# Early second pick, last expert sums in PSUM, and another order of heads in a two-layer hybrid decoder step

## The diff under test

The pick of block 1 is made right after the plan of the expert stage, ahead of block 0's silu and of the table of all ranks, and block 1 is gathered right after block 0's gate product (a third pick of the first expert would get the same treatment, but the first expert has two blocks here). For the three blocks of the last set the gate of each slot is brought to slot order by a small product, ScalarE multiplies by it in its copy, the scatter products of the three blocks are summed in PSUM (two banks for each token tile), and VectorE adds one sum for each tile. In attention, the last stick-breaking head goes behind five softmax heads instead of two, and the places of heads and of the parts of the sample weights change.

```diff
--- before.py
+++ after.py
@@ -185,13 +185,13 @@
 UNITS = 4 * NU
 POSITIONS = 9
 HEAD_PLACES = {"score": [(0, 1), (0, 3), (0, 6), (0, 9), (0, 12), (1, 8), (1, 11), (2, 0)] +
-               [(2, 2), (2, 5), (2, 8), (2, 10), (2, 12), (3, 1), (3, 3), (3, 5)],
-               "weights": [(0, 1), (0, 3), (0, 6), (0, 9), (0, 12), (1, 8), (1, 11), (2, 1)] +
-               [(2, 3), (2, 6), (2, 9), (2, 11), (3, 0), (3, 2), (3, 4), (3, 6)],
-               "probs": [(0, 4), (0, 7), (0, 10), (1, 0), (1, 3), (1, 11), (2, 1), (2, 3)] +
-               [(2, 5), (2, 9), (2, 11), (3, 0), (3, 2), (3, 4), (3, 6), (3, 7)]}
+               [(2, 2), (2, 4), (2, 7), (2, 9), (2, 11), (3, 2), (3, 4), (3, 5)],
+               "weights": [None] * 7 + [(2, 1)] +
+               [(2, 3), (2, 5), (2, 8), (2, 10), (2, 12), (3, 3), (3, 5), (3, 6)],
+               "probs": [(0, 4), (0, 7), (0, 10), (1, 0), (1, 3), (1, 11), (2, 1), (2, 2)] +
+               [(2, 4), (2, 6), (2, 9), (2, 11), (3, 2), (3, 4), (3, 6), (3, 7)]}
 WEIGH_PLACES = {(0, 0): (1, 0), (0, 1): (1, 0), (0, 2): (1, 0), (0, 3): (1, 0),
-                (1, 0): (2, 1), (1, 1): (2, 3), (1, 2): (2, 7), (1, 3): (2, 8)}
+                (1, 0): (2, 1), (1, 1): (2, 3), (1, 2): (2, 5), (1, 3): (2, 6)}
 RMS_PLACE = (3, 9)
 OWN_BANKS = 7
 
@@ -208,9 +208,10 @@
             if turned is not None:
                 steps.append(("sum", turned))
                 turned = None
-            for kind in ("probs", "score", "weights"):
+            for kind in ("probs", "weights", "score"):
                 heads = [h for h, at in enumerate(HEAD_PLACES[kind]) if at == (phase, n)]
                 steps += [(kind, h) for h in heads]
+                steps += [("weights", h) for h in heads if kind == "score" and h < OWN_BANKS]
                 if kind == "probs" and heads:
                     turned = heads[0]
             steps += [("weigh", *x) for x, at in WEIGH_PLACES.items() if at == (phase, n)]
@@ -255,7 +256,7 @@
     assert at_step("sum", _n - 3) < at_step("score", _n) and at_step("weights", _n - 1) < at_step("score", _n)
 
 HEAD_ORDER = [(1, h) for h in range(HEADS)] + [(0, h) for h in range(HEADS)]
-HEAD_ORDER = HEAD_ORDER[0:7] + HEAD_ORDER[8:10] + HEAD_ORDER[7:8] + HEAD_ORDER[10:]
+HEAD_ORDER = HEAD_ORDER[0:7] + HEAD_ORDER[8:13] + HEAD_ORDER[7:8] + HEAD_ORDER[13:]
 UNITS_OF = {"key": 4, "probs": 1, "merge": 2}
 UNIT_AT, ATT_UNITS = {}, 0
 for _step in ORDER:
@@ -324,8 +325,21 @@
             ready = ready[1:] + fresh
             fresh, due = [], False
         if step[0] == "D" and MOE_STEPS[step[1]][2] == STAGES - 1:
-            fresh += [("scatter", step[2], t) for t in range(T)]
-    return out + ready + fresh
+            if MOE_STEPS[step[1]][0] != SETS[-1]:
+                fresh += [("scatter", step[2], t) for t in range(T)]
+    return with_sums(out + ready + fresh)
+
+
+LAST = [b for b, (pos, _) in enumerate(BLOCK_LIST) if pos in SETS[-1]]
+SUM_BANK = (4, 0, 6)
+
+
+def with_sums(steps):
+
+    ends = [n for n, x in enumerate(steps) if x[0] == "D" and x[2] in LAST and MOE_STEPS[x[1]][2] == STAGES - 1]
+    done = [steps[n][2] for n in ends]
+    sums = [[("sum", b, t) for t in ((0, 1, 2) if b == done[-1] else (0, 2, 1))] for b in done]
+    return steps[:ends[-1]] + sums[0] + steps[ends[-1]:] + sums[1] + sums[2]
 
 
 def in_turn(steps):
@@ -391,7 +405,7 @@
         picked[x] += [("pick", b)]
         fetched[y] += [("gather", b)]
         turned[z] += [("turn", b)]
-    steps = [("pick", early[0]), ("gather", early[0]), ("turn", early[0])]
+    steps = [("pick", early[0]), ("gather", early[0]), ("turn", early[0]), ("pick", early[1])]
     waiting = []
     for i, (what, at) in enumerate(PIECES):
         for x, b in enumerate(blocks_of(MOE_STEPS[at][1])):
@@ -401,9 +415,9 @@
             steps.append((what, at, b))
             steps += waiting
             waiting = [("T", at, b)] if what == "U" else []
-            if i == 0 and x == 0:
-                for y in early[1:]:
-                    steps += [("pick", y), ("gather", y), ("turn", y)]
+            if i == 0 and x + 1 < len(early):
+                steps += [("gather", early[x + 1]), ("turn", early[x + 1])]
+                steps += [("pick", y) for y in early[x + 2:x + 3]]
             if x == 0:
                 steps += picked[i]
         steps += fetched[i] + turned[i]
@@ -446,6 +460,7 @@
 Y_AT = {b: n for n, b in enumerate(FINISHED)}
 PICKED = [x[1] for x in MOE_ORDER if x[0] == "pick"]
 PICK_AT = {b: n for n, b in enumerate(PICKED)}
+assert PICKED[0:2] == blocks_of(0)[0:2] == [0, 1]
 WHICH = {b: 3 if pos in HALF else 2 if pos in some[1:] else k for some in SETS for pos in some for k, b in enumerate(blocks_of(pos))}
 
 
@@ -490,6 +505,7 @@
         sb_bias = sb("sb_bias", [P, LAYERS, HEADS])
         row_head = sb("row_head", [P, HEADS])
         sb_bias_rows = sb("sb_bias_rows", [P, LAYERS])
+        slot_gate = sb("slot_gate", [P, len(LAST)])
         stats = sb("stats", [P, 2, 8])
         norm = sb("norm", [P, T, 24])
         dstat = sb("dstat", [P, 4])
@@ -607,6 +623,7 @@
         logits_done, logits_copied, chosen_ready = sem("logits_done"), sem("logits_copied"), sem("chosen_ready")
         gate_exped, ranks_done, plan_ready = sem("gate_exponentials"), sem("ranks_done"), sem("plan_ready")
         pick_ready = sem("pick_ready")
+        summed, sums_added = sem("last_sums_done"), sem("last_sums_added")
         e_gu, e_exp, e_used, e_down = sem("expert_gate_up"), sem("expert_exp"), sem("expert_used"), sem("expert_down")
         pb_full, pb_act, y_copied, added = sem("pair_banks_full"), sem("pair_banks_copied"), sem("y_copied"), sem("scatter_added")
         o_pick, o_full, o_copied2, o_gu = sem("spill_pick"), sem("spill_banks_full"), sem("spill_copied"), sem("spill_gate_up")
@@ -1304,6 +1321,12 @@
                     last = pe.transpose(b[:, t * P:t * P + ROWS[t]], pick[0:ROWS[t], t, :], ident[0:ROWS[t], 0:ROWS[t]])
                 return last
 
+            def gates_of_slots(b, x):
+
+                for t in range(T):
+                    last = pe.matmul(b, pick[0:ROWS[t], t, :], gate_of[0:ROWS[t], t, x:x + 1], start=t == 0, stop=t == T - 1)
+                return last
+
             def turn_tiles(b, src, n):
 
                 for j in range(n):
@@ -1357,10 +1380,10 @@
                                              start=first and half == 0 and j == 0, stop=final and half == 1 and j == per - 1)
                 return last
 
-            def scatter_rows(b, pT, y, t, h):
+            def scatter_rows(b, pT, y, t, h, start=True, stop=True):
 
                 rows = slice(BT * h, BT * h + BT)
-                return pe.matmul(b[0:ROWS[t], :], pT[rows, t * P:t * P + ROWS[t]], y[rows, :], start=True, stop=True)
+                return pe.matmul(b[0:ROWS[t], :], pT[rows, t * P:t * P + ROWS[t]], y[rows, :], start=start, stop=stop)
 
             for step in MOE_ORDER:
                 if step[0] == "gather":
@@ -1370,7 +1393,10 @@
                         gather_half(pair_bank(u)).then_inc(pb_full, 1)
                     else:
                         gather_rows(pair_bank(u)).then_inc(pb_full, 1)
-                    turn_pick(pair_bank(u + 1)).then_inc(pb_full, 1)
+                    last = turn_pick(pair_bank(u + 1))
+                    if step[1] in LAST:
+                        last = gates_of_slots(pair_bank(u + 1)[:, CH - 1:CH], step[1])
+                    last.then_inc(pb_full, 1)
                 elif step[0] == "turn":
                     pe.wait_ge(pb_act, PB_ACT["gather", step[1]] + 1)
                     turn_tiles(pair_bank(PB_AT[step]), xstage, FPC // 2 if is_half(step[1]) else FPC).then_inc(pb_full, 1)
@@ -1411,8 +1437,24 @@
                     out = [pair_bank(u + h) for h in range(2)]
                     for h in range(2):
                         scatter_rows(out[h], pickT[PICK_PLACE[b]], y_sb[Y_AT[b] % 3], t, h).then_inc(pb_full, 1)
+                elif step[0] == "sum":
+                    _, b, t = step
+                    order = [x[1] for x in MOE_ORDER if x[0] == "sum" and x[2] == t]
+                    pe.wait_ge(y_copied, Y_AT[b] + 1)
+                    if b == order[0] and t == 0:
+                        pe.wait_ge(e_used, GU_ALL)
+                        pe.wait_ge(pb_act, PB_ACT_ALL)
+                        pe.wait_ge(added, ADD_ALL)
+                    elif b == order[0] and t == 1:
+                        pe.wait_ge(y_copied, max(Y_AT[x] for x in LAST if Y_BANK[x] in (0, 1)) + 1)
+                    for h in range(2):
+                        last = scatter_rows(bank(SUM_BANK[t] + h), pickT[PICK_PLACE[b]], y_sb[Y_AT[b] % 3], t, h,
+                                            b == order[0], b == order[-1])
+                    if b == order[-1]:
+                        last.then_inc(summed, 1)
 
             pe.wait_ge(plan_ready, 1)
+            pe.wait_ge(sums_added, T)
             pe.wait_ge(added, ADD_ALL)
             pe.wait_ge(pb_act, PB_ACT_ALL)
```

(22 more changed lines are left out.)

## The program it belongs to

```python
def stick_breaking(q, k, v, qpos, sb_bias):
    z = jnp.einsum('bqhd,bkhd->bhqk', q, k) * scale + sb_bias
    valid = kpos[None, :] < qpos[:, None]
    log_beta = jax.nn.log_sigmoid(z)
    log_keep = jnp.where(valid, jax.nn.log_sigmoid(-z), 0.0)
    later = lax.cumsum(log_keep, axis=3, reverse=True) - log_keep
    a = jnp.where(valid, jnp.exp(log_beta + later), 0.0)
    return jnp.einsum('bhqk,bkhd->bqhd', a, v)

def moe_swiglu(x, w_router, we_gate, we_up, we_down):
    top_val, top_idx = lax.top_k(x @ w_router, TOP_K)
    gates = jnp.sum(softmax(top_val)[..., None] * one_hot(top_idx, N_EXPERTS), axis=-2)
    out = jnp.zeros_like(x)
    for e in range(N_EXPERTS):
        out = out + gates[..., e:e + 1] * swiglu(x, we_gate[e], we_up[e], we_down[e])
    return out

# per layer
x = layer_norm(ALPHA * x + merge_groups(o_a, o_b, g_a, g_b, w_o))
x = layer_norm(ALPHA * x + ffn(x))
```

## Baseline

| | us |
|---|---|
| time, median of 3 | 1957.42 (1954.55 to 1966.08) |
| the profiled execution's own time | 1964.75 |
| its span in the trace | 1962.9 |
| PE busy | 1809.4 (92%) |
| DVE busy | 659.4 (34%) |
| ACT busy | 294.1 (15%) |

### Profiler output for the unedited kernel

The page is one execution under the profiler, slowest core; times in us unless marked ns, Lnnn a source line. Parts: engine busy times, 40 slices in busy tenths (PEclk is TensorE's granted clock), DMA queues, the critical chain, the costliest instruction groups (busy, mean ns, idle before and its releaser), DMA issues.

```text
span 1962.9 us, 24746 instructions
## 1 busy us (share of the span) xinstructions
PE 1809.4 (92%) x9976; PEld 860.8 (44%) x9976; DVE 659.4 (34%) x1059; ACT 294.1 (15%) x661; POOL 45.0 (2%) x88
## 2 busy tenths in 40 slices
PE   8998879999999998878799999899989999999993
PEld 4555435877534655433433333343333335233340
DVE  0155654433103155554513122215030402431324
ACT  0056331100000045422100000010000001000000
POOL 0020000000000020000000000000000000000000
PEclk9999989999999999988699999999999999999995
DMA  8397898899989197898259999999999999999950
GB/s 303 119 317 246 287 281 321 317 384 366 377 327 318 45 311 233 288 294 282 87 213 367 391 392 397 391 396 386 349 391 352 390 371 396 391 347 376 395 225 25
DMA packets 240566, 610.90 MB, mean 311 GB/s; under 512 B 13506, under 2 KB 16578, under 8 KB 237378
## 3 DMA queue, kind: packets, MB, share of 16 engines
q1 hardware_dynamic: 236482, 537.71, 76.1%
q0 software_dynamic: 3968, 71.57, 9.6%
HBM read 603.34 MB, written 72.74 MB: 344 GB/s over the span
## 4 chain that ended last, share of the span: by engine, by line
PE 80%; DVE 7%; DMA 7%; SPq 2%; ACT 2%; issue 2%; DVEq 0%; ACTq 0%
PE psum L1319 23%; PE psum L1356 11%; PE psum L1212 9%; PE psum L999 6%; PE psum L953 5%; PE psum L1243 4%; PE psum L1001 3%; PE psum L1180 3%; DMA ring<-in_we_gate 3%; PE psum L1079 2%; SPq L853 2%; PE psum L1363 2%; DMA ring<-in_we_down 2%; PE psum L1330 2%; DMA ring<-in_cache_swa_v 2%
## 5 line engine op out<-in xcount | busy, mean ns | idle before, releaser
L1319 PE MATMUL psum<-ring,kv_or_h 128*64 128x512 f32 (+1 forms) x2560 | 498.8, 546 | 13.7 <-DMA ring<-in_we_gate 10.7
L1319 PEld LDWEIGHTS psum<-ring,kv_or_h 128*64 128x64 f32 x2560 | 184.7, 138 | 313.2 <-issue 288.4
L1356 PE MATMUL psum<-ring,kv_or_h 128*64 128x512 f32 x1120 | 249.2, 598 | 6.9 <-DMA ring<-in_we_down 3.9
L1212 PE MATMUL psum<-xT,ring 128*128 128x288 f32 (+2 forms) x768 | 174.3, 391 | 0.7 <-ACT xT L1462 0.7
L1212 PEld LDWEIGHTS psum<-xT,ring 128*128 128x128 f32 x768 | 140.2, 195 | 34.5 <-ACT xT L1462 1.0
L953 PE MATMUL psum<-ident,ring 128*128 128x128 f32 x952 | 131.5, 284 | 22.9 <-ACT ring L1448 15.8
L1356 PEld LDWEIGHTS psum<-ring,kv_or_h 128*64 128x64 f32 x1120 | 80.0, 137 | 158.6 <-issue 154.0
L953 PEld LDWEIGHTS psum<-ident,ring 128*128 128x128 f32 x952 | 104.9, 144 | 76.2 <-issue 41.0
L1448 ACT COPY ring<-psum 128x512 f32<-128x512 f32 (+1 forms) x240 | 122.4, 579 | 61.3 <-PE psum L953 61.1
L2003 DVE RECIPROCAL q_or_o<-q_or_o 128x512 f32<-128x512 f32 (+2 forms) x48 | 130.5, 2720 | 1.6
L2024 DVE TENSOR_TENSOR xT<-xT,psum 128x512 f32<-128x512 f32 (+2 forms) x48 | 27.9, 582 | 297.8 <-PE psum L1319 260.6
(11 more groups left out here) (229 smaller groups left out, 1332.6 us busy)
## 6 DMA issues: line engine op xcount, KB each, us to landing
ring<-in_we_gate SPq DMA_DIRECT2D x56, 2048.0 KB, 18.5
ring<-in_we_up SPq DMA_DIRECT2D x56, 2048.0 KB, 18.4
ring<-in_we_down SPq DMA_DIRECT2D x56, 2048.0 KB, 17.3
ring<-in_cache_sb_k SPq DMA_DIRECT2D x128, 256.0 KB, 4.4
ring<-in_cache_sb_v SPq DMA_DIRECT2D x128, 256.0 KB, 4.0
out<-in_cache_swa_k POOLq DMA_DIRECT2D x16, 2040.0 KB, 10.9
out<-in_cache_swa_v POOLq DMA_DIRECT2D x16, 2040.0 KB, 11.6
ring<-in_w_in SPq DMA_DIRECT2D x12, 2048.0 KB, 19.6
```

The source lines that it names most:

```text
L1212: last = pe.matmul(bank(2 + 2 * (f % 2) + a)[:, cols], w[:, k, j * P:(j + 1) * P], xTv[:, k, cols], start=k == 0, stop=k == KD - 1)
L1319: last = pe.matmul(b[BT * h:BT * h + BT, 0:width], x[:, k % FPC, k // FPC, :], moving, start=k == 0, stop=k == KD - 1)
L1356: last = pe.matmul(b[BT * h:BT * h + BT, :], hT_of[:, j, half, :], f[:, h * CH:(h + 1) * CH], start=first and half == 0 and j == 0, stop=f ...
```

## On the chip

Run time went down by 1.3%.

| | before | after |
|---|---|---|
| time, median, us | 1960.59 (1954.55 to 1966.08, 4 runs) | 1935.15 (1931.65 to 1936.89, 4 runs) |
| the profiled execution's own time | 1964.75 | 1936.89 |
| span in the trace | 1962.9 | 1935.1 |

The ratio of after to before is 0.9869, 95% interval 0.9833 to 0.9905: about 25.7 us less (18.6 to 32.7 us). The median of before is of four executions here, and of three in the table of the time before.

What follows compares the result with a forecast made beforehand. The expert stage was taken as bound by weight loads and TensorE together, with single dependences setting the pace at its start and end. Gains 7 + 15.5 - 1 + 1.5 = 23 us, from 1957.4 to about 1934.5; predicted 1935 us, range 1926 to 1947.

Steps and rivals of the forecast that it cites:

- The end: Last expert set's scatters to the last norm: summing in PSUM lets the norm begin near 1932 us, 15.5 us less.
- the gap of 5.6 us ahead of the norm: Behind the last addition, near 1927 us: the same 5.6 us was kept, so the norm begins near 1932 us.
- The start of the expert stage: Block 1's earlier pick lets its gather follow block 0's gate product: 5.9 us, plus 1 us for clock; gain 7 us.
- the higher clock: Block 1's gather of 4.31 us should run nearer the full clock; with the 96 products behind it, 1 us added.
- the shift would pass through the load-bound stretch: Expert stage: ring slots come free earlier, so the later load-bound stretch should shift with the 7 us gain.
- The cost of bringing gates to slot order: Last expert set: turning gates into slots adds about 1 us to TensorE in all.
- Attention: Both layers: the stick-breaking head's VectorE chain moves off the wait for sample weights; only 1.5 us counted.
- The danger that was named: Attention: moved head delays value buffers and loads, 15 us per layer, giving about 1964 us; chance of slower 0.03.

## Afterwards

### Why the prediction was right

The forecast was 1935 us (1926 to 1947 us), against 1957.4 us; measured were 1935.15 us, a ratio of 0.9869 (0.9833 to 0.9905). **The main cause of the gain is the end of the kernel**: from the first scatter of the last expert set to the last norm it took 36.48 us before and 17.90 us after, 18.6 us less, and with this part of the change alone the whole kernel took 1940.53 us against 1959.07 us (ratio 0.988, 0.9838 to 0.9922). The second cause is the early pick, 7.7 us. That the time came within 1 us of the forecast is in part luck: the gain was 25.7 us and not 23, and the median of before rose from 1957.4 to 1960.6 us with a fourth execution. Point by point:

- **The end: mechanism right, size too small.** Forecast were 15.5 us less, by summing in PSUM so that TensorE no longer waits for VectorE; measured were 18.6 us. Before, TensorE and VectorE took turns over one pair of PSUM banks: seven waits of TensorE of 1.6 us each, and VectorE behind it; for the last five pairs the granted clock was 0.50 besides, and they took 1.92 to 2.08 us instead of 1.05 to 1.13 us, which is 4.6 us together. When the kernel before was run with three pairs of banks in rotation and the nine additions kept on VectorE, this stretch fell to 22.07 us, and no pair was slow, so 14.4 of the 18.6 us come from breaking this mutual wait and the slow pairs that came with it, and the other 4.2 us from adding once for each token tile and from a shorter gap ahead of the norm. The forecast counted 16.0 us from the first scatter to the last addition, nine pairs at 1.13 us and one product of 3.7 us among them; it was 14.2 us, with 12.5 us instead of 13.9 us up to the last product. And it took the gap of 5.6 us ahead of the norm over unchanged; it was 3.67 us. Reading the count of spilled blocks ahead of the additions is 0.9 us of that (with the read put behind them the gap was 4.60 us, in one execution); the rest is not explained. The forecast's own terms, 16.0 and 5.6 us, make 14.9 us less, which it took as 15.5.
- **The start of the expert stage: mechanism right, size near.** Forecast were 7 us from making the pick of the second block earlier, measured 7.8 us in the stretch itself (from the first gate product to that of the second block 21.48 us before, 13.67 us after) and 7.7 us some 650 us later, at the first gather of the last set (mean of three kernels with the early pick against four without). The gather ran at the higher clock as forecast, 2.89 us at a granted clock of 1.00, for 4.31 us at 0.67; the 96 products behind it did not get faster (22.41 and 22.52 us). That the shift would pass through the load-bound stretch was an inference, and it held: the next load into the ring was issued 39.1 us behind the first pick before and 31.4 us behind it after. With the early pick alone the kernel took 0.9945 of the time before (0.992 to 0.997).
- **The cost of bringing gates to slot order: mis-sized.** Forecast was 1 us, measured 2.5 us: three groups of six products with a single column, each group 0.84 us, which is the time of its weight loads and not of the columns that move. The stretch from the first gather of the last set to its first scatter grew from 285.04 to 287.59 us.
- **Attention: a gain was forecast and none was seen.** Forecast was 1.5 us for both layers. With the new order of heads alone the time was 1.0 of that before (0.9976 to 1.0024), which leaves room for 4.7 us either way, so 1.5 us is neither shown nor excluded. TensorE waited 3.94 us for the last value load of layer 1 before and not at all after, but attention of layer 1 was no shorter: 281.5 us in the mean of four kernels with the old order, 281.4 us in three with the new one. The danger that was named, a moved head that makes the loads start later in both layers and costs 30 us, did not come.

Put together from the traces: 18.6 + 7.7 - 2.5 + 0 = 23.8 us, for 25.7 us (18.6 to 32.7) measured. The forecast's sum of 23 us was close because two errors of its terms went opposite ways: the end and the start came out 3.1 and 0.7 us larger, the gates and attention each 1.5 us worse.

The difference of 27.8 us between the two traces (1962.9 and 1935.1 us) is not all due to the change. The first pick of the expert stage came at 946.7 to 958.3 us in four traces whose code up to there is the same, and at 949.9 us in the changed kernel; with 954.1 us before, 4.2 us of the 27.8 us lie ahead of everything that was shown to matter.

### What to carry to other kernels

Where two engines hand a pair of buffers back and forth, count the turns at the end of a kernel. Here each turn of one pair of banks took 2.7 us, and 3.7 us once the clock was lower, for 1.4 us of VectorE, and nothing ran beside it after the last weights were used. Try more buffers first, since they alone gave 14.4 us of 18.6 us here; fewer, larger additions come on top. To see whether a gain ahead of a load-bound stretch survives, compare the distance between two marks far behind it, here 650 us later, and not the end times, which moved by over 10 us between executions of the same code (the kernel before took 1949.1 to 1968.9 us in 19 executions).

### What the runs showed of the hardware

- **A matmul with one moving column costs as much as its weight load.** Six in a row took 0.84 us, 0.14 us each, though only one column moved in each, and weight loads filled 0.83 us of it.
- **The same products run at two speeds from one execution to the next.** The first 16 projection products of layer 1 took 10.18 us (before), 8.83 us (the run with more banks) and 7.13 us (after); TensorE had been idle for 3.6 us ahead of each. The 16 first output products of layer 1 took 8.29 us before and 7.13 us after. The granted clock in these stretches was 0.50 in the first 6 of the 10.18 us, 0.86 for the 8.29 us and 1.00 where it took 7.13 us. The Trainium skill, "TensorE: Matmul & The Clock Gate", section "What's actually happening", says that the same kernel has 6, 11 or 14 products at the lower clock in different runs. These rows agree that it differs: up to 3 us at one such place.
- **Fewer, larger additions took less time.** VectorE's additions from PSUM with 1024 columns took 3.47 us for three tiles, 1.16 us each. Pairs of 512 columns with the gate in the same instruction took 1.33 us each in an unbroken row of eight. Width and kind of instruction changed together, so which of them saves the 0.17 us is not shown.
